# Identity, same-token and chunk matrices made on chip; mask, head norm weights and lambdas loaded once and spread by TensorE

## What was changed

- The identity, the same-token matrix and the second chunk matrix leave `cst` and become `made` (128 x 3 x 128). POOL writes two tables of whole numbers, `places` (row less column, and chunk number less row, both plus 128), with two IOTA instructions. DVE takes them modulo 32 and compares with 128 or 0 (three instructions), ahead of everything else that it does.
- The mask is loaded once per own token (32 x 256, `own_mask`) and spread to 128 partitions by a product with the same-token matrix; both head norm weights and the four lambda vectors are loaded as one row of 512 (`head_row`) and spread by a product with the row of ones. Both products stand on PE behind the embedding bias and ahead of the first `turn_h`. ACT copies the results out of PSUM (three copies) ahead of its first copy to `hT`.
- `cst` shrinks to 128 x 164. PE no longer waits for it; DVE does, at the key rotation. Loads in bytes: `cst` 411,648 to 83,968; `gain_h` and `lamv` 262,144 to `own_mask` and `head_row` 34,816. SBUF space is the same, since `made` and `mask` take what `cst` gives up.

```diff
@@ -86,15 +87,11 @@
 SLOTS = 16
 
 
-C_ID = 0
-C_SAME = C_ID + P
-C_MASK = C_SAME + P
-C_ROPE = C_MASK + S
+C_ROPE = 0
 C_ROPEQ = C_ROPE + T * ROPE_W
 C_IOTA = C_ROPEQ + ROPE_W
 C_CHUNK = C_IOTA + TOPK
-C_CHUNKT = C_CHUNK + N
-C_END = C_CHUNKT + P
+C_END = C_CHUNK + N
 
 
 def row_group(n, block):
...
@@ -238,6 +236,10 @@
     lamv = over("lamv", [P, 4, DIFF_DQ], SMALL + 4 * KB)
     one_row = over("one_row", [1, P], SMALL + 5 * KB)
     emb_stats = over("emb_stats", [P, T, 4, 6], SMALL + 5 * KB + 512)
+    places = over("places", [P, 2, P], SMALL, I32)
+    places_mod = over("places_mod", [P, 2, P], SMALL + KB, I32)
+    head_row = over("head_row", [1, 4 * DH], SMALL + 6 * KB)
+    own_mask = over("own_mask", [OWN, S], SMALL + 8 * KB)
     k_rope_tmp = over("k_rope_tmp", [P, 2, 2, T * DIL_HEADS * HALF_DIL], QW)
 
     zT = over("zT", [P, KT, PER * P], HT)
...
@@ -278,16 +280,15 @@
                  RING + (LAST_TILES + i - FREE_SLOTS) % SLOTS * 4 * D) for i in range(ROW_SLOTS)]
 
     bank = [nc.alloc_psum_tensor(f"bank{b}", [P, W], F32) for b in range(8)]
-    ident = cst[:, C_ID:C_ID + P]
-    same = cst[:, C_SAME:C_SAME + P]
-    chunkT = cst[:, C_CHUNKT:C_CHUNKT + P]
+    ident, same, chunkT = (made[:, i, :] for i in range(3))
 
     sem = nc.alloc_semaphore
 
     x_in = [sem(f"x_in{t}") for t in range(T)]
     emb_in = [sem("emb_g_in"), sem("emb_b_in")]
-    const_in, gain_h_in, lam_in, gain_rows_in, keys_in = (sem(n) for n in (
-        "const_in", "gain_h_in", "lam_in", "gain_rows_in", "keys_in"))
+    const_in, mask_in, head_row_in, gain_rows_in, keys_in = (sem(n) for n in (
+        "const_in", "mask_in", "head_row_in", "gain_rows_in", "keys_in"))
+    placed, shaped, const_spread, const_out = (sem(n) for n in ("placed", "shaped", "const_spread", "const_out"))
     w_in = [sem(f"w_in{s}") for s in range(SLOTS)]
     w_used = sem("w_used")
     fills, map_zeros = sem("fills"), sem("map_zeros")
...
@@ -467,6 +469,8 @@
         @block.gpsimd
         def _(pool):
             nc.gpsimd.memset(one_row[:], 1.0).then_inc(fills, 1)
+            nc.gpsimd.iota(places[:, 0, :], pattern=[[-1, P]], base=P, channel_multiplier=1).then_inc(placed, 1)
+            nc.gpsimd.iota(places[:, 1, :], pattern=[[1, N], [0, OWN]], base=P, channel_multiplier=-1).then_inc(placed, 1)
             nc.gpsimd.memset(mhalf[:], -0.5).then_inc(fills, 1)
             pool.wait_ge(fills, 2)
             pool.wait_ge(emb_var, 1)
...
@@ -499,8 +503,8 @@
             for i, row in enumerate(emb_rows):
                 act.dma_start(row[:], emb_gb[:, i]).then_inc(emb_in[i], 16)
             act.dma_start(cst[:], constants).then_inc(const_in, 16)
-            act.dma_start(gain_h[:], head_gain).then_inc(gain_h_in, 16)
-            act.dma_start(lamv[:], lambdas.partition_broadcast(P)).then_inc(lam_in, 16)
+            act.dma_start(own_mask[:], log_counts).then_inc(mask_in, 16)
+            act.dma_start(head_row[:], head_rows).then_inc(head_row_in, 16)
 
             def bias_out(q):
                 act.wait_ge(emb_b_spread, q + 1)
...
@@ -508,6 +512,12 @@
 
             for q in range(4):
                 bias_out(q)
+            act.wait_ge(const_spread, 2)
+            nc.scalar.copy(mask[:], bank[CONST_BANKS[0]][:, 0:S]).then_inc(const_out, 1)
+            nc.scalar.copy(gain_h[:], bank[CONST_BANKS[1]][:, 0:2 * DH].rearrange("p (g d) -> p g d", g=2)
+                           ).then_inc(const_out, 1)
+            nc.scalar.copy(lamv[:], bank[CONST_BANKS[1]][:, 2 * DH:4 * DH].rearrange("p (v d) -> p v d", v=4)
+                           ).then_inc(const_out, 1)
             for j in range(KT // 2):
                 act.wait_ge(h_turned, j + 1)
                 nc.scalar.copy(hT[:, 2 * j:2 * j + 2, :], turn_bank(j).rearrange("p (k s) -> p k s", k=2)
...
@@ -648,6 +658,12 @@
             done, step_of = chain.done, chain.step
 
 
+            dve.wait_ge(placed, 2)
+            n = step_of(nc.vector.tensor_scalar(places_mod[:], places[:], OWN - 1, None, ALU.bitwise_and))
+            nc.vector.tensor_scalar(made[:, 0, :], places[:, 0, :], P, None, ALU.is_equal).then_inc(shaped, 1)
+            dve.wait_ge(chain.sem, n)
+            nc.vector.tensor_scalar(made[:, 1:3, :], places_mod[:], 0, None, ALU.is_equal).then_inc(shaped, 1)
+
             for t in range(T):
                 dve.wait_ge(x_in[t], 16)
                 for q in range(4):
...
@@ -782,11 +798,10 @@
 
             def lambda_sums():
 
-                dve.wait_ge(lam_in, 16)
+                dve.wait_ge(const_out, 3)
                 for m in range(2):
                     done(nc.vector.tensor_tensor(lamv[:, 2 * m, :], lamv[:, 2 * m, :], lamv[:, 2 * m + 1, :], ALU.mult))
                     nc.vector.tensor_reduce(lams[:, m:m + 1], lamv[:, 2 * m, :], AX_X, ALU.add).then_inc(lam_sums, 1)
-                dve.wait_ge(gain_h_in, 16)
                 step_of(nc.vector.tensor_scalar(gain_h[:, 1, :], gain_h[:, 1, :], 1.0 - LAM_INIT, None, ALU.mult))
 
             def lambda_difference():
...
@@ -801,6 +816,7 @@
             nc.vector.tensor_copy(k_rows[:, 1, :], bank[K_BANKS[1]][:]).then_inc(k_out_dve, 1)
             dve.wait_ge(k_out_dve, 1)
             dve.wait_ge(k_out_act, 1)
+            dve.wait_ge(const_in, 16)
             for stage in (key_rotation(DIFF_HEADS * ROT, DIL_HEADS, ROT, HALF_DIL, 0, k_rope_tmp[:, 0])
                           + key_rotation(0, 2 * DIFF_HEADS, MAP_ROT, HALF_DIFF, 2 * HALF_DIL, k_rope_tmp[:, 1])):
                 stage()
...
@@ -1005,7 +1021,14 @@
             spread_gain(1)
             for q in range(1, 4):
                 spread_bias(q)
-            pe.wait_ge(const_in, 16)
+
+            pe.wait_ge(shaped, 2)
+            pe.wait_ge(mask_in, 16)
+            nc.tensor.matmul(bank[CONST_BANKS[0]][:, 0:S], same[0:OWN, :], own_mask[:], start=True, stop=True
+                             ).then_inc(const_spread, 1)
+            pe.wait_ge(head_row_in, 16)
+            nc.tensor.matmul(bank[CONST_BANKS[1]][:], one_row[:], head_row[:], start=True, stop=True
+                             ).then_inc(const_spread, 1)
 
             def turn_h(j):
                 pe.wait_ge(emb_normed, T * (j + 1))
...
@@ -1020,6 +1043,8 @@
 
             def rotated_keys(j):
 
+                if j == 0:
+                    pe.wait_ge(const_out, 3)
                 for k in range(2):
                     kt = 2 * j + k
                     wait_tile(pe, rot_tile(kt // (KT // ROT_TILES)))
...
@@ -1382,18 +1407,18 @@
 
         "w_query": tiles(np.asarray(peer_w_query)[0].reshape(KT // 2, 2, P, N, UNITS, 2 * P)
                          .transpose(4, 0, 2, 1, 3, 5)),
-        "head_gain": a(np.repeat(np.stack([np.asarray(dil_norm_g)[0], np.asarray(subln_g)[0]])[None], P, axis=0)),
-        "lambdas": a(np.concatenate([lambda_q1, lambda_k1, lambda_q2, lambda_k2])),
+        "head_rows": a(np.concatenate([dil_norm_g, subln_g, lambda_q1, lambda_k1, lambda_q2, lambda_k2], axis=1)),
         "ln_gains": a(np.stack([np.asarray(v)[0].reshape(N, W) for v in (ln1_g, ln1_b, ln2_g, ln2_b)], axis=1)),
         "keys_t": a(np.asarray(peer_sub_keys)[0].transpose(3, 0, 1, 2).reshape(P, 2 * PEER_HEADS, N_KEYS)),
         "peer_u": a(np.asarray(peer_u)[0]),
         "peer_v": a(np.asarray(peer_v)[0]),
     }
     tokens = np.asarray(x)[0]
-    in_maps = [{"x": a(tokens[core_order(c)]), "constants": shape_constants(c), **shared} for c in range(CORES)]
+    in_maps = [{"x": a(tokens[core_order(c)]), "constants": shape_constants(c), "log_counts": shape_mask(c),
+                **shared} for c in range(CORES)]
 
     nc = _bacc.Bacc("TRN2", target_bir_lowering=False, num_devices=1)
-    order = ["x", "emb_gb", "constants", "w_k_rot", "w_k", "w_q", "w_v", "w_out", "w_query", "head_gain", "lambdas", "ln_gains",
+    order = ["x", "emb_gb", "constants", "log_counts", "w_k_rot", "w_k", "w_q", "w_v", "w_out", "w_query", "head_rows", "ln_gains",
              "keys_t", "peer_u", "peer_v"]
     args = [nc.dram_tensor(n, in_maps[0][n].shape, F32, kind="ExternalInput").ap() for n in order]
     args.append(nc.dram_tensor("wide_out", (P, W), F32, kind="ExternalOutput").ap())
```

More of the change, by code:

```diff
@@ L28 @@
 U32 = mybir.dt.uint32
+I32 = mybir.dt.int32
 ACT = mybir.ActivationFunctionType
@@ L117, in core_order, with shape_mask @@
     return (np.arange(S) + OWN * core) % S
-def shape_constants(core):
-    c = np.zeros((P, C_END), np.float32)
-    part = np.arange(P)
+def shape_mask(core):
     pos = core_order(core)
-    c[:, C_ID:C_ID + P] = np.eye(P, dtype=np.float32)
-    c[:, C_SAME:C_SAME + P] = part[:, None] % OWN == part[None, :] % OWN
     q, k = pos[:OWN, None], pos[None, :]
@@ L130, in shape_constants @@
         count += near & (q % dilation == k % dilation)
-    log_count = np.where(count > 0, np.log(np.maximum(count, 1)), -1e30)
-    c[:, C_MASK:C_MASK + S] = np.tile(log_count, (N, 1))
+    return np.where(count > 0, np.log(np.maximum(count, 1)), -1e30).astype(np.float32)
+def shape_constants(core):
```

(12 more changed lines are left out.)

## The computation

```
h = layer_norm(x, ln_emb_g, ln_emb_b)
# mixer: 12 dilated heads (three windows) and 4 differential heads, all on proj = h @ w_in
s = where(mask, q k^T * dh**-0.5, -1e30)              # per window and dilation; outputs mixed by lse
dil_out = head_rms(dil_out, dil_norm_g)
lam = exp(sum(lambda_q1 * lambda_k1)) - exp(sum(lambda_q2 * lambda_k2)) + lam_init
od  = head_rms((softmax(s1) - lam * softmax(s2)) @ v, subln_g) * (1 - lam_init)
h = layer_norm(alpha * h + concat(dil_out, od) @ w_out, ln1_g, ln1_b)
# PEER: top 16 product keys per head, gathered rows of peer_u and peer_v
h = layer_norm(alpha * h + peer_ffn(h), ln2_g, ln2_b)
```

## The kernel as it stood

| | |
|---|---|
| median of 3 runs | 478.39 us |
| profiled execution, its own time | 478.08 us |
| its span on the slowest core (core 6) | 476.2 us (1.9 us less than its time) |
| spans of the 8 cores | 471.0 to 476.2 us |
| busy on core 6 | PE 307.2, DVE 158.5, POOL 93.6, ACT 45.2 us |
| DMA on core 6 | 155.53 MB, mean 327 GB/s |

### One profiled run, no edit

The page is one execution under the profiler, slowest core; times in us unless marked ns, Lnnn a source line. Parts: engine busy times, 40 slices in busy tenths (PEclk is TensorE's granted clock), DMA queues, the critical chain, the costliest instruction groups (busy, mean ns, idle before and its releaser), DMA issues.

```text
span 476.2 us, 5982 instructions; the slowest of 8 cores (471.0 to 476.2 us)
## 1 busy us (share of the span) xinstructions
PE 307.2 (65%) x2618; PEld 130.4 (27%) x2618; DVE 158.5 (33%) x323; ACT 45.2 (9%) x110; POOL 93.6 (20%) x75
## 2 busy tenths in 40 slices
PE   5699999999999999989685331000000465656663
PEld 1244435655658555522232010000000000000000
DVE  2822055313132111120206019999996200000002
ACT  1201112111221100030010011000000100000000
POOL 0100000000000000000002722888886222200000
PEclk9999999999999999968788555555555555555556
DMA  7999999999999899999999999999999999999991
GB/s 222 268 345 345 341 348 332 349 317 343 331 341 348 303 319 337 340 347 343 346 343 338 321 332 348 341 345 338 343 334 323 349 331 338 343 347 344 337 353 54
DMA packets 21807, 155.53 MB, mean 327 GB/s; under 512 B 2434, under 2 KB 2690, under 8 KB 2962
## 3 DMA queue, kind: packets, MB, share of 16 engines
q1 hardware_dynamic: 12096, 87.30, 54.4%
q0 software_dynamic: 9216, 67.11, 41.2%
q10 hardware_dynamic: 468, 0.72, 0.8%
HBM read 154.86 MB, written 0.26 MB: 326 GB/s over the span
## 4 chain that ended last, share of the span: by engine, by line
PE 42%; DMA 15%; another core or an unknown queue 12%; POOL 9%; DVE 4%; issue 2%; ACT 2%; ACTq 0%; SPq 0%
PE bank L978 12%; DMA rows<-peer_v,pick_row 10%; POOL rows L492 9%; PE bank L1138 7%; PE bank L1204 6%; DMA ring<-w_query 5%; PE bank L1105 5%; PE bank L1230 3%; PE bank L1037 3%; PE bank L984 2%; PE bank L1249 1%; PE bank L1145 0%; ACT qw L544 0%; PE bank L1292 0%
## 5 line engine op out<-in xcount | busy, mean ns | idle before, releaser
L978 PE MATMUL bank<-rows,spread_coef 128*32 128x512 f32 x256 | 61.9, 1060 | 110.5 <-DMA rows<-peer_v,pick_row 110.5
L962 DVE CUSTOM_DVE_ANT_0 rows<-rows,x_rep 128x2048 f32<-128x2048 f32 x32 | 71.3, 2287 | 4.4 <-DMA rows<-peer_u,pick_row 4.3
L492 POOL DMA_INDIRECT rows<-peer_v,pick_row x32 | 46.5, 1454 | 39.2 <-PE bank L978 27.7
L492 POOL DMA_INDIRECT rows<-peer_u,pick_row x32 | 43.9, 1370 | 49.9 <-DVE pick_row L937 40.7
L978 PEld LDWEIGHTS bank<-rows,spread_coef 128*32 128x32 f32 x256 | 6.5, 141 | 165.8 <-DMA rows<-peer_v,pick_row 165.8
L867 DVE BATCH_NORM_STATS2 wide_stats<-bank 128x6 f32<-128x512 f32 x2 | 1.4, 699 | 120.8 <-PE bank L978 120.8
L478 POOL TENSOR_TENSOR rms<-rms,mhalf 128x4 f32<-128x4 f32 x1 | 1.0, 1013 | 187.0 <-DVE rms L859 187.0
L1306 PE MATMUL bank<-ring,h1T 128*32 128x256 f32 x256 | 22.1, 503 | 16.0 <-DMA ring<-w_query 12.8
L1027 PE MATMUL bank<-ring,hT 128*128 128x512 f32 x64 | 32.0, 647 | 0.0
L1204 PE MATMUL bank<-probsT,h 128*128 128x512 f32 (+2 forms) x76 | 31.6, 545 | 0.0
L1138 PE MATMUL bank<-hT,qwT_even 128*128 128x256 f32 x96 | 25.8, 393 | 0.0
(11 more groups left out here) (168 smaller groups left out, 255.6 us busy)
## 6 DMA issues: line engine op xcount, KB each, us to landing
ring<-w_q SPq DMA_DIRECT2D x16, 1024.0 KB, 27.9
ring<-w_v SPq DMA_DIRECT2D x16, 1024.0 KB, 24.8
ring<-w_out SPq DMA_DIRECT2D x16, 1024.0 KB, 9.4
ring<-w_query SPq DMA_DIRECT2D x16, 1024.0 KB, 19.6
ring<-w_k SPq DMA_DIRECT2D x12, 1024.0 KB, 32.7
ring<-w_k_rot SPq DMA_DIRECT2D x4, 1024.0 KB, 25.0
h<-x SPq DMA_DIRECT2D x2, 1024.0 KB, 9.4
keysT<-keys_t SPq DMA_DIRECT2D x1, 1024.0 KB, 12.9
```

The lines of the kernel that those rows point to most:

```text
L492: nc.gpsimd.indirect_dma_start(rows[g % ROW_SLOTS][:], None, peer_u if g < PICKS else peer_v, bass.IndirectOffsetOnAxis(pick_row[:, k:k + ...
L962: nc.vector.tensor_tensor_reduce(u_rows[:], u_rows[:], x_rep[:], 1.0, 0.0, ALU.mult, ALU.add, pre[:, k:k + 1]).then_inc(dotted, 1)
L978: ins = nc.tensor.matmul(out_bank[n * OWN:(n + 1) * OWN, :], stationary, tile[:, n * W:(n + 1) * W], start=start, stop=stop)
```

## A guess before measuring

PE's unbroken run, from its first weight product, was taken to set the pace to 163 us, DMA the rest. Core 3: 21.7 + 6.28 + 446.8 = 474.8 us span, 477.0 on the median; range 475.4 to 479.6.

## Measured

The edit hardly moved the run time (-0.3%).

The changed kernel takes 476.91 us, the kernel before 478.17 (medians of 20 runs each). The ratio of after to before is 0.997, with a 95% interval from 0.9962 to 0.9978: 1.4 us faster.

The account below looks back on a forecast made before the run.

Parts of the forecast that it names:

- A byte saved in the front buys nothing by itself, for DMA would only wait longer at 160 us.: Ahead of PE's first weight product: PE sets the pace up to 163 us, so only an earlier PE start counts.
- a late front is paid at the end almost in full: Span less the third turn of `h` agreed to 2.5 us on three cores whose third turns lie 4.6 us apart.
- The rival that named it: Whole kernel: bytes are the bound, 0.56 MB at 339 GB/s, 1.6 us; within the larger-gain case, chance 0.12.
- an unchanged wait at 160 us: Sign near 160 us that bytes were the bound after all, worth 1.6 us.
- SP's pause before `w_out`: SP's queue without a free slot, 141.65 to 163.14 us on core 6; forecast to become longer.
- P: Time when both POOL IOTAs are done: taken as 8.7 us, bounds 1.6 and 16.0; costs nothing under 10.0.
- The traffic's drop in 6 to 8 us: Core 6's front, 195 GB/s against 324 before: read, with little weight, as something else loading until about 8 us.
- The slower rival: Front: matrices come late, slower by over 1 us from P = 12.4, 481.0 us at P = 14; chance 0.21.
- PE's chain: Front: two new products take 2.67 us, first turn at 19.5, first weight product at 21.7, the latest chain.
- the bias end, 16.84: Front of PE: the embedding bias spreads end at 16.84 us on core 3, taken the same on core 6.
- Core 3 becomes the slowest at 474.8: Whole span: core 3 loses 0.8 us in the front, 21.7 + 6.28 + 446.8 = 474.8 us, and is now slowest.
- The rest is 445 to 447 again: Sign: span behind the start of the third turn of `h` stays 445 to 447 us, or the prediction is wrong.

Follow-up runs that it names:

- the repeated run: The changed kernel measured again with no edit, against the kernel before: ratio 0.9967, 477.11 us against 478.49.

## Looking back

### Why the prediction came out as it did, step by step

The size was right: 477.0 forecast, 476.91 measured. The reason was not, and that the two agree is luck.

- **"A byte saved in the front buys nothing by itself, for DMA would only wait longer at 160 us."** This is the step that failed, with its twin, "a late front is paid at the end almost in full". They were inferred from three cores of one execution, one of which (6) happened to be at PE's limit. On the other seven no clear pause stands at 158 to 166 us (0.92 the lowest share): they were at DMA's. The second execution of before has three cores that pause and five that don't. The runs show DMA's two parts, 0.52 MB of bytes (0.999 against 0.997, 1.0 us) and the row read 128 times (0.998, 1.0 us), and the earlier front alone worth nothing (0.9996). The parts sum to 2.0 and the change gives 1.4. That lies within the intervals, but it is what PE's limit behind the change would do: DMA pauses for 1.0 us in the mean (0.6 in the repeated run), and a further delay of PE is paid (4.7 to 5.4 of 5.3 us). The gain is DMA's, up to where PE's limit begins; the forecast had PE's alone, of the same size by chance.
- **The rival that named it.** "If bytes were the bound after all, 0.56 MB at 339 GB/s is 1.6 us" stood among the rivals, with a chance of 0.12 as part of a larger gain. Its sign was to be an unchanged wait at 160 us. SP's pause before `w_out` was indeed unchanged (core 2: 21.3 before, 137.24 to 158.70 after, 21.5), against the forecast that it would be longer. But that sign was badly chosen: it is as long in either case.
- **P**, when the matrices' tables are there: 8.7 taken, 1.42 measured, just under the lower bound of 1.6. The traffic's drop in 6 to 8 us, read as a code load, is there after the change as well (221 GB/s on core 2, 307 ahead of it and 295 behind) with POOL idle and done. The slower rival hung on P alone and is out.
- By the Trainium skill, GPSIMD Engine Reference, section Instruction dispatch, the first call into freshly loaded code waits about 6 us. The trace does not agree: an IOTA stands at 0.99 us and a power at 1.55 us with no such wait ahead of them, though no row shows whether code was loaded. The measurement decides.
- **PE's chain.** Two products 2.67 forecast; from the start of the mask's to the first turn it is 17.77 - 15.07 = 2.70. The first weight product was forecast within 0.5 of 21.7 on cores 3 and 6 and came at 19.66 and 19.83. The term that was off is the bias end, 16.84: on core 3 it is now 6.38 + 8.90 = 15.28, and two turns take 1.89 instead of 2.16. But the change didn't do that. The ten bias rows start anywhere from 6.4 to 7.9 us in the kernel before and in the changed one, and which core is late is another in each execution. Cores 3 and 6 were late before (7.91 and 7.92), core 7 (7.75) is now, and its start of 21.04 is the one to hold against 21.7: 0.7 less.
- **Core 3 becomes the slowest at 474.8.** It spans 474.2, and core 2 is the slowest with 476.4. The forecast traced the front of single cores; which core is the late one changes with each execution.
- **The rest is 445 to 447 again.** It is 445.8 to 449.6, and 450.0 and 450.4 on cores 3 and 5 of the kernel before with its loads late, which are at DMA's limit. What the prediction called its check were cores at two limits with like numbers. As forecast, the first weight product waits for no tile, on none of the eight cores, the spans are closer in the repeated run (471.4 to 473.8), and the new loads are there when PE wants them.

```profile
6.00:8.00 2.00, 0.69 (x1) 0.49 (x2) 0.68 (x2) 0.00 (x0) 0.00 (x0) 1.00 0.89 221
```

That is the drop on core 2 after the change, the stretch that answers to the earlier trace rows.

### What to carry to other kernels

Where two resources are both near full, look for the place where one of them goes idle, on all cores. Here a stretch with the DMA share clearly under 1 meant that PE was the limit of that core, and no such stretch that bytes counted. A queue that waits for slots is no such place. A check that rests on three cores of one execution should be tried on all eight, and in a second execution, before it carries a forecast, above all with an effect of 0.3% and single executions that lie 2.6 us apart.

### What the runs showed of the hardware

- A load that reads one row of 1 KB for all 128 partitions brought one core of each pair down to 203 to 218 GB/s in 16 to 22 us at a DMA share of 0.98 to 1.03, while its partner moved 340 to 373. Issued 25 us later, it did the same in 34 to 40 us (200 to 258 against 359 to 375). The same bytes from 128 rows had no such effect (330 to 348 on all cores). Which core it is changes from one execution to the next. Why, and why a like load on top of the change brought no such stretch, stays open.
- POOL runs its first IOTA at 0.99 us; 128x128 whole numbers take 0.22 us, the power of 128x1 0.64, and DVE's modulo of 128x256 0.29.
- The granted clock of one core fell to 0.50 (1.2 GHz) from 63 to 69 us in one execution, with PE busy 5.79 of these 6.00 us and all of the time from 60 to 62 us, and stayed at 1.00 on the other seven with the same program. The core lost 3.0 us by it.
